# Weight units streamed in pairs as 16 KB rows, with four gate units at the end of the stream

**Trace summary.** The page is one execution under the profiler, slowest core; times in us unless marked ns, Lnnn a source line. Parts: engine busy times, 40 slices in busy tenths (PEclk is TensorE's granted clock), DMA queues, the critical chain, the costliest instruction groups (busy, mean ns, idle before and its releaser), DMA issues.

```text
span 849.8 us, 6792 instructions; the slowest of 8 cores (839.2 to 849.8 us)
## 1 busy us (share of the span) xinstructions
PE 674.1 (79%) x2528; PEld 410.8 (48%) x2528; DVE 563.5 (66%) x471; ACT 316.1 (37%) x327; POOL 5.0 (1%) x18
## 2 busy tenths in 40 slices
PE   7778986997898999695797758657787778787866
PEld 2533333377666774132464435334454545454543
DVE  3867765767486783228778776776666776666674
ACT  4241010131321210005464444535555575555653
POOL 1000000000000000000000000000000000000000
PEclk9778978898998999998789889889899999999999
DMA  9999999999999999999999999999999999999981
GB/s 282 340 346 349 330 336 349 345 320 340 344 344 331 339 345 347 334 343 342 345 337 335 347 342 342 335 343 341 344 338 340 339 343 338 337 340 342 340 307 45
DMA packets 39174, 281.04 MB, mean 331 GB/s; under 512 B 4387, under 2 KB 4515, under 8 KB 5158
## 3 DMA queue, kind: packets, MB, share of 16 engines
q1 hardware_dynamic: 38896, 279.82, 96.8%
q10 hardware_dynamic: 246, 0.79, 0.3%
HBM read 280.07 MB, written 0.52 MB: 330 GB/s over the span
## 4 chain that ended last, share of the span: by engine, by line
DMA 65%; PE 17%; DVE 9%; ACT 4%; SPq 2%; issue 1%; DVEq 0%; ACTq 0%
DMA raw<-w_ada 22%; DMA raw<-w_up 20%; DMA raw<-w_dn 20%; DVE acc L653 4%; DMA raw<-w_uk 4%; DVE split L832 3%; ACT split L518 3%; PE ps L1044 2%; SPq L332 2%; PE ps L1021 2%; PE ps L962 2%; PE ps L1057 2%; PE ps L984 1%; PE ps L1080 1%; PE ps L1133 1%
## 5 line engine op out<-in xcount | busy, mean ns | idle before, releaser
L832 DVE TENSOR_TENSOR split<-raw,split 128x2048 fp32r<-128x2048 f32 x111 | 253.8, 2291 | 123.4 <-ACT split L518 123.3
L518 ACT ACTIVATE split<-raw 128x2048 fp32r<-128x2048 f32 x111 | 211.6, 1911 | 175.0 <-DMA raw<-w_up 109.3
L653 DVE SCALAR_TENSOR_TENSOR acc<-raw,csil,acc 128x1024 f32<-128x1024 f32 x171 | 219.6, 1284 | 63.6 <-DMA raw<-w_ada 57.1
L1133 PE MATMUL ps<-split,small 128*128 128x512 f32 x256 | 105.8, 413 | 45.8 <-DVE split L832 45.6
L1133 PE MATMUL ps<-split,h_parts 128*128 128x512 f32 x192 | 90.3, 470 | 64.3 <-DVE split L832 61.3
L1134 PE MATMUL ps<-split,small 128*128 128x512 f32 x256 | 101.2, 395 | 0.0
L1133 PEld LDWEIGHTS ps<-split,h_parts 128*128 128x128 f32 x192 | 42.4, 221 | 96.6 <-issue 51.2
L1133 PEld LDWEIGHTS ps<-split,small 128*128 128x128 f32 x256 | 48.6, 190 | 74.7 <-issue 66.0
L1134 PE MATMUL ps<-split,h_parts 128*128 128x512 f32 x192 | 84.7, 441 | 0.0
L962 PE MATMUL ps<-raw,feat 128*128 128x512 f32 x128 | 64.6, 651 | 0.0
L1151 PE MATMUL ps<-raw,feat 128*64 128x512 f32 x128 | 58.4, 598 | 0.0
(11 more groups left out here) (172 smaller groups left out, 536.6 us busy)
## 6 DMA issues: line engine op xcount, KB each, us to landing
raw<-w_ada SPq DMA_DIRECT2D x95, 1024.0 KB, 31.6
raw<-w_up SPq DMA_DIRECT2D x64, 1024.0 KB, 33.9
raw<-w_dn SPq DMA_DIRECT2D x64, 1024.0 KB, 33.5
raw<-w_wo SPq DMA_DIRECT2D x16, 1024.0 KB, 28.5
raw<-w_uq SPq DMA_DIRECT2D x6, 1024.0 KB, 23.7
feat<-xt SPq DMA_DIRECT2D x4, 1024.0 KB, 11.5
raw<-w_cq SPq DMA_DIRECT2D x4, 1024.0 KB, 32.4
raw<-w_ckv SPq DMA_DIRECT2D x4, 1024.0 KB, 33.2
```

Of the source, the lines that this page charges most:

```text
L518: A(parts_of(x)[0], src, ACT.Copy).then_inc(hi_done, 1)
L653: op_ = V.scalar_tensor_tensor(out=to, in0=src[:, k], scalar=csil[:, 0, row:row + 1], in1=to, op0=ALU.mult, op1=ALU.add)
L832: V.tensor_tensor(low, src, high.bitcast(F32), ALU.subtract).then_inc(lo_done, 1)
L1133: M(o, st, low[:, cols], start=first, stop=False)
```

**Timings so far.**

- median of 3 runs: 847.7 us
- the profiled execution's own time: 851.6 us
- its span (slowest core; the others from 839.2): 849.8 us
- TensorE busy: 674.1 us, 79%
- VectorE busy: 563.5 us, 66%
- ScalarE busy: 316.1 us, 37%
- memory read: 280.07 MB, 330 GB/s over the span
- chain that ended last: DMA 65%, TensorE 17%, VectorE 9%, ScalarE 4%

**Task.**

```python
def squared_relu_mlp(h, w_up, w_down):            # 2048 x 8192, 8192 x 2048
    return jnp.square(jax.nn.relu(h @ w_up)) @ w_down

def sublayer(x, c_act, w_ada, b_ada, g_pre, g_post, fn):
    shift, scale, gate = jnp.split(c_act @ w_ada + b_ada, 3, axis=-1)
    h = rmsnorm(x, g_pre) * (1 + scale[:, None, :]) + shift[:, None, :]
    return x + gate[:, None, :] * rmsnorm(fn(h), g_post)

def reference(...):                               # x (1, 512, 2048) f32, one layer
    c_act = jax.nn.silu(c)
    x = sublayer(x, c_act, ada_w[0, 0], ada_b[0, 0], norm_pre[0, 0], norm_post[0, 0], mla_mixer)
    return sublayer(x, c_act, ada_w[0, 1], ada_b[0, 1], norm_pre[0, 1], norm_post[0, 1], squared_relu_mlp)
```

**Patch.** Where two neighbouring units in the stream are units `2n` and `2n+1` of kind `ada`, `up` or `dn`, they are loaded by one transfer of 2 MB into two neighbouring slots. The memory layout stays: the 256 rows of 8 KB of the two units are taken two at a time, as 128 rows of 16 KB. So one slot gets the even rows of both units and the other the odd rows. What is multiplied with such a weight is woven alike: the conditioning vector and two other small vectors by a 0/1 matrix on TensorE at the start (`pick`), the MLP's input as it is written (`x2n`), the hidden values as they are transposed, and the column sums of the second shift and scale. The last two `dn` units and the last two `ada` units stay single, but woven. The order is changed so that pairs start at even places, and the rope unit leaves the ring for a buffer of its own. `LATE` is 4, and three of the four late gates come ahead of the matmul that sums the squares (`sq_fold`) instead of one of three.

```diff
-LATE = 3
+LATE = 4
...
 def ada_after(kind, c):
-    if (kind, c) == STEPS[0] or kind == "dn" and c < 5:
-        return 2
-    return 1 if (kind, c) == ("dn", 5) else 0
+    return 2 if (kind, c) == STEPS[0] or kind == "dn" and c < 5 else 0
...
+def twins(u):
+    (kind, i), (other, j) = ORDER[u], ORDER[u + 1]
+    return kind in TWIN_KINDS and u % 2 == 0 and kind == other and i % 2 == 0 and j == i + 1
+
+TWIN_KINDS = ("ada", "up", "dn")
+SINGLES = [("dn", 4 * CHUNKS - 2), ("dn", 4 * CHUNKS - 1), ("ada", ADA_UNITS - 2), ("ada", ADA_UNITS - 1)]
+PAIR_AT = [u for u in range(len(ORDER) - 1) if twins(u) and ORDER[u] not in SINGLES]
+FIRST = {v: u for u in PAIR_AT for v in (u, u + 1)}
...
+    def woven(v, k, h):
+        return v.rearrange("p (i k q h) -> p i k q h", i=2, k=4, h=2)[:, :, k, :, h]
+    MOVED = ((C_C, KT, 2), (C_PRE + KT, KT, 4), (C_BIAS + SHIFT2, 2 * KT, 4))
...
         for u, x in enumerate(ORDER):
             if u >= RAW:
                 read(sp, ORDER[u - RAW])
-            src = units[x[0]][x[1]]
-            if x != HALVED:
-                sp.dma_start(raw[:, u % RAW, 0:src.shape[1]], src).then_inc(raw_full[u % RAW], 16)
+            if x == ("cq", 0):
+                sp.dma_start(rope_raw, units["rope"][0]).then_inc(rope_full, 16)
+            if u in PAIR_AT:
+                continue
+            kind, i = x
+            if kind in TWIN_KINDS:
+                both = units[kind][i - i % 2:i - i % 2 + 2].rearrange("i (q h) n -> (i q) (h n)", h=2)
+                src = both[:, i % 2 * UNIT:i % 2 * UNIT + UNIT]
...
+            elif u in FIRST:
+                s = FIRST[u] % RAW
+                sp.dma_start(raw[:, s:s + 2, :].rearrange("p s n -> p (s n)"), both).then_inc(raw_full[s], 16)
+            else:
+                sp.dma_start(raw[:, u % RAW, :], src).then_inc(raw_full[u % RAW], 16)
...
-        act.wait_ge(par_full, 16)
+        act.wait_ge(pick_out, 1)
         A(csil[:, 1, :], pcol[:, C_C:C_C + KT], ACT.Exp, scale=-1.0).then_inc(c_exp, 1)
...
+        pe.wait_ge(par_full, 16)
+        pe.wait_ge(consts, 2)
+        for first, n, k in MOVED:
+            to, src = (v.rearrange("p (m i k) -> p m i k", i=2, k=k) for v in (ps[:, 2, first:first + n], pcol[:, first:first + n]))
+            for h in (0, 1):
+                for i in (0, 1):
+                    op_ = M(to[OWN * i:OWN * i + OWN, :, h, :], pick[:, h, :], src[:, :, i, :], start=True, stop=True)
+        op_.then_inc(pick_ps, 1)
...
+            wave = up_rows[:, c % 2, :].rearrange("p (a q h) -> p a q h", a=2, h=2)
             for k in range(4):
-                op_ = M(ps[:, c % 2, k * OWN:(k + 1) * OWN], up_rows[:, c % 2, k * P:(k + 1) * P], two_eye[:], start=True, stop=True)
+                op_ = M(ps[:, c % 2, k * OWN:(k + 1) * OWN], wave[:, k // 2, :, k % 2], two_eye[:], start=True, stop=True)
...
-        late_gate(0)
+        for g in range(LATE - 1):
+            late_gate(g)
         pe.wait_ge(relu_done, CHUNKS)
         for h in (0, 1):
             pe.wait_ge(y_sq, 5 + h)
             op_ = M(ps[:, 0, 0:1], fold[:], stat[:, 32 + h:33 + h], start=h == 0, stop=h == 1)
         op_.then_inc(sq_fold, 1)
-        late_gate(1)
-        late_gate(2)
+        late_gate(LATE - 1)
```

More of the change, by code:

```diff
@@ L103, in weights @@
             if every and n % every == every - 1:
-                fill(1)
+                fill(2)
     for j in range(4):
-        fill(7 if j == 3 else 8)
-        if j == 0:
-            order.append(("rope", 0))
+        fill(8)
         order.extend((("cq", j), ("ckv", j)))
-    fill(1)
     fill(6)
-    weights("uq", 0, 6, 1)
-    weights("uk", 0, 4, 1)
+    weights("uq", 0, 6, 2)
+    weights("uk", 0, 4, 2)
     fill(8)
[L116 to L120, removed]
+    weights("uv", 0, 2)
+    fill(10)
+    order.extend((("uv", 2), ("wo", 0)))
     fill(4)
-    weights("wo", 0, 4, 2)
-    weights("uv", 3, 4)
-    weights("wo", 4, 16, 2)
+    weights("wo", 1, 3, 2)
+    order.extend((("wo", 3), ("uv", 3)))
+    weights("wo", 4, 16, 4)
     fill(2)
@@ L143 @@
 AT = {x: n for n, x in enumerate(ORDER)}
-NUMBER = {x: n for n, x in enumerate(x for x in ORDER if x[0] not in ("ada", "rope"))}
+NUMBER = {x: n for n, x in enumerate(x for x in ORDER if x[0] != "ada")}
+def twins(u):
[5 more added lines that the diff above has]
+FIRST = {v: u for u in PAIR_AT for v in (u, u + 1)}
+FULL = {}
+for u in range(len(ORDER)):
+    first = FIRST.get(u, u)
+    FULL[u] = (first % RAW, sum(1 for v in range(first % RAW, first + 1, RAW) if FIRST.get(v, v) == v))
 SPLITS = [x for x in ORDER if is_split(x)]
@@ L193, in trunk @@
     w_rope = work_p[:, 0:UNIT].rearrange("p (k m) -> p k m", k=KT)
+    rope_raw = work_p[:, UNIT:UNIT + 1024]
+    pick = latent[:, 0:2 * OWN].rearrange("p (h q) -> p h q", h=2)
     p_t = work_p[:].rearrange("p (k m) -> p k m", k=TT)
@@ L257, in trunk @@
     raw_full = [sem(f"raw_full{s}") for s in range(RAW)]
+    rope_full, pick_ps, pick_out = sem("rope_full"), sem("pick_ps"), sem("pick_out")
     half_full = [sem(f"half_full{k}") for k in (0, 1)]
@@ L283, in filled @@
     def filled(eng, x):
-        u = AT[x]
-        eng.wait_ge(raw_full[u % RAW], 16 * (u // RAW + 1))
-        return raw[:, u % RAW, :]
+        slot, count = FULL[AT[x]]
+        eng.wait_ge(raw_full[slot], 16 * count)
+        return raw[:, AT[x] % RAW, :]
     def used(eng, x):
@@ L298, in read @@
             eng.wait_ge(ada_step, 2 * ADA_BEFORE[x[1]] + 2)
-        elif x[0] == "rope":
-            eng.wait_ge(rope_out, 2)
         elif is_split(x):
@@ L329, in _ @@
                 read(sp, ORDER[u - RAW])
-            src = units[x[0]][x[1]]
-            if x != HALVED:
-                sp.dma_start(raw[:, u % RAW, 0:src.shape[1]], src).then_inc(raw_full[u % RAW], 16)
-            else:
+            if x == ("cq", 0):
[6 more added lines that the diff above has]
+                src = both[:, i % 2 * UNIT:i % 2 * UNIT + UNIT]
+            else:
+                src = units[kind][i]
+            if x == HALVED:
                 for k in (0, 1):
@@ L345, in _ @@
         G = nc.gpsimd
+        G.memset(pick, 0.0).then_inc(consts, 1)
+        pool.wait_ge(consts, 1)
+        G.affine_select(out=pick, in_=pick, compare_op=ALU.not_equal, fill=1.0, base=0,
+                        pattern=[[-1, 2], [-2, OWN]], channel_multiplier=1).then_inc(consts, 1)
         G.memset(ident[:], 0.0).then_inc(consts, 1)
@@ L351, in _ @@
         G.memset(mask_v.bitcast(F32), 0.0).then_inc(consts, 1)
-        pool.wait_ge(consts, 6)
+        pool.wait_ge(consts, 8)
         G.affine_select(out=ident[:], in_=ident[:], compare_op=ALU.not_equal, fill=1.0, base=0,
@@ L358, in _ @@
                         pattern=[[-1, P]], channel_multiplier=1).then_inc(consts, 1)
-        pool.wait_ge(consts, 9)
+        pool.wait_ge(consts, 11)
         G.affine_select(out=two_eye[:], in_=two_eye[:], compare_op=ALU.not_equal, fill=1.0, base=-OWN,
@@ L363, in _ @@
                         pattern=[[-1, P]], channel_multiplier=1).then_inc(consts, 1)
-        pool.wait_ge(consts, 11)
+        pool.wait_ge(consts, 13)
         G.affine_select(out=fold[:], in_=fold[:], compare_op=ALU.not_equal, fill=1.0, base=OWN,
@@ L393, in _ @@
         A(wide[:], ps[:, 7, :], ACT.Sqrt, bias=eps_col, scale=1.0 / D).then_inc(rms_sd, 1)
-        src = filled(act, ("rope", 0))[:, 0:1024].rearrange("p (k a e) -> p k a e", k=KT, a=2)
+        act.wait_ge(rope_full, 16)
+        src = rope_raw.rearrange("p (k a e) -> p k a e", k=KT, a=2)
         for d in (0, 1):
@@ L398, in _ @@
         act.wait_ge(mask_full, 16)
-        act.wait_ge(consts, 13)
+        act.wait_ge(consts, 15)
         A(mask_v[0:1, :], mask_row, ACT.Copy).then_inc(mask_done, 1)
@@ L619, in _ @@
         V.memset(ones[:], 1.0).then_inc(ones_done, 1)
+        dve.wait_ge(pick_ps, 1)
+        for first, n, _ in MOVED:
+            V.tensor_copy(pcol[:, first:first + n], ps[:, 2, first:first + n]).then_inc(pick_out, 1)
         dve.wait_ge(pos_full, 16)
         V.tensor_copy(pos_f, pos_row.bitcast(I32)).then_inc(pos_cast, 1)
+        dve.wait_ge(pick_out, 3)
         dve.wait_ge(c_exp, 1)
@@ L746, in _ @@
         dve.wait_ge(rot_read, 2)
-        dve.wait_ge(consts, 13)
+        dve.wait_ge(consts, 15)
         for r in range(4):
@@ L825, in _ @@
         for n in range(4):
-            V.tensor_scalar(x2n[:, blocks[n]], res[:, blocks[n]], stat[0:OWN, 50:51], None, ALU.mult).then_inc(xn2_done, 1)
+            V.tensor_scalar(x2n.rearrange("t (a h k i q) -> t a i k q h", a=2, h=2, k=4, i=2)[:, n // 2, n % 2],
+                            res[:, blocks[n]].rearrange("t (k q h) -> t k q h", k=4, h=2), stat[0:OWN, 50:51], None,
+                            ALU.mult).then_inc(xn2_done, 1)
         def lo(x):
@@ L919, in col_sum @@
             for i in range(8):
-                op_ = M(ps[:, sum_bank(a), i:i + 1], acc[:, a % 2, i * P:(i + 1) * P], ones[:, 0:1],
-                        start=a > 0, stop=a > 0 or i == 7)
```

(9 more changed lines are left out.)

**Outcome.** The edit cost 0.81% of the run time.

The changed kernel takes 857.02 us, the median of six runs (852.43 to 858.59), against 849.78 us for the kernel before, measured beside it (six runs, 847.07 to 856.78). The ratio is 1.0081, 95% interval 1.0053 to 1.0109: it is slower, by 0.8%. The ratio leaves out one of the six runs (857.18 us), in which the cores of one die had a lower granted clock, 0.84 to 0.85, and ran longer. The execution that was profiled was the shortest of the six, 852.43 us, with a span of 850.6 us on its slowest core, core 1. So this trace shows less of the loss than most executions have.

The account below looks back on a forecast made before the run. The prediction took the weight stream to bound the kernel. From 847.7 us it took 2.1 us off the tail and 2 to 3 us for a faster stream, nothing for a dry queue: 843 us, range 830 to 849.

Parts of the forecast that it names:

- an empty queue: Ring of 14 slots holding 43 us: longest slot wait 28.0 us, so no dry queue expected despite coarser pairs; nothing added.
- The strongest way to be wrong: Latent projection: coarser ring runs dry 3 us in each of four waits, no rate gain, about 858 us; slower given 0.10.
- The rate: Whole weight stream: 16 KB rows halve most packets; gain likeliest 2 to 3 us if time per packet has a fixed part.
- a tenth to an eighth of 19 us: Share taken as likeliest, as 2 to 3 us, of the bound from streaming at 349 GB/s everywhere.
- The fourth late unit: Tail behind the last dn unit: that unit comes 3.1 us earlier, a late gate costs TensorE 1.9 us, tail gains 2.1 us.
- The weaving: Small work for the interleaved rows, claimed to lie off the path; no time was put in the sum.
- the two gains together: Stream rate, 2 to 3 us, and the tail with a fourth late unit, 2.1 us, both expected to shorten the kernel.

**Why the prediction was wrong.**

**The main cause.** Pairs of `ada` units ahead of the MLP, in the new order of the stream, let its queue run empty near 290 us: on the slowest core the 16 DMA engines were busy for 0.78 of the 50 us from 270 to 320, so 11 us were lost there. In that order the first two `uv` units, `uv0` and `uv1`, stand side by side, and the next to want their two slots is one pair of `ada` units. It can't be issued before TensorE has read `uv1`; SyncE waits 30 us for that, and all that follows in the stream waits with it. The prediction was 843 us (830 to 849), faster; measured was 857.02 us, against 849.78 us for the kernel before (847.7 us with the three runs that the prediction started from). Four kernels that differ only in which transfers are paired settle it:

| pairs | us | ratio to before | DMA share 270 to 320 us, mean of 8 cores (lowest) | GB/s 440 to 800 us, mean of 8 cores |
|---|---|---|---|---|
| none | 849.33 | 0.9993 | 0.94 (0.88) | 339.5 |
| in the MLP | 849.05 | 0.9982 | 0.95 (0.86) | 342.2 |
| ahead of the MLP | 857.99 | 1.0082 | 0.83 (0.72) | 339.2 |
| both (the change) | 857.02 | 1.0081 | 0.90 (0.78) | 343.0 |
| (kernel before) | 849.78 | 1 | 1.00 (0.99) | 340.5 |

Pairs ahead of the MLP cost 8.7 us without the others (857.99 - 849.33) and 8.0 us with them (857.02 - 849.05). By the ratios, which allow for the kernel before as measured beside each, it is 0.9% and 1.0%, 7.6 and 8.4 us. In the MLP they are worth 0.3 to 1.0 us, which is within the intervals. On the slowest core of each profiled execution, the kernel with pairs ahead of the MLP has a share of 0.73 from 270 to 320 us, 0.27 x 50 = 13.5 us lost, and the one without pairs 0.88, 6.0 us. That is 7.5 of the 10.8 us between the spans of these two cores (859.9 and 849.1).

**The step that failed.** The prediction put an empty queue at nothing in its sum, for this reason: 14 slots hold 43 us of the stream, the longest wait for a slot was 28.0 us, so no dry queue. That took the waits of the kernel before as those of the kernel after. A wait is set by where a unit stands in the stream, and the change moved `uv1` from place 81 to 75. One of these six places is the rope unit's, which left the ring and is still loaded, so `uv1` comes 5 units or about 15.5 us earlier at 3.1 us per unit, while TensorE reads it no sooner. The longest wait for the multiplication with `uv` units went from 6.5 to 29.9 us on the slowest cores. The comparison with 43 us was wrong too: the ring is not full of outstanding transfers when a wait begins. In the changed kernel the last issue ahead of the wait ended at 270.9 us and the queue was all but empty from 292 us, so it held some 21 us. The latent projection, where the prediction looked for danger, also held SyncE for up to 30.0 us on that core and the queue lasted. The strongest way to be wrong that the prediction named put 3 us of dry queue at each of four waits there, and 858 us; that this is so near the measured 857.02 us is luck, as the time was lost at another place and in one piece.

**Why pairs make it worse.** Two slowest cores can be laid side by side, both with a granted clock of 0.81 from 270 to 320 us: core 4 of the kernel without pairs, and core 0 of the one with pairs ahead of the MLP. SyncE's issues on the first (start, us, issue), and then what the queue moved on each (packets, MB, share; first without pairs, then with) from the last issue ahead of the two slots until TensorE has read `uv1`:

```profile
266.72 0.33 SPq L364 DMA_DIRECT2D raw<-w_wo  x1
274.94 26.04 SPq L364 DMA_DIRECT2D raw<-w_ada  x4
...
q1 hardware_dynamic: 1359, 9.83, 89.2%
...
q1 hardware_dynamic: 661, 7.41, 64.5%
```

That stretch is as long with the pair as without: 32.7 us (273.25 to 305.96) and 32.6 us (267.05 to 299.67). Without pairs the slot of `uv0` is filled at 274.9 us, as soon as `uv0` is read, and only the next issue waits for `uv1`, 24.4 us. With a pair both wait, 32.6 us, so one unit less, 1.05 MB, goes out in between. And with pairs the queue held 1.4 MB less when the stretch began (7.4 against 8.8 MB); why, no run shows. Together that is 2.4 MB, some 7 us at 341 GB/s, as the two shares say. With the old order and no pairs the share is 1.00 on every core; with the new order and no pairs it is 0.94 as their mean, which doesn't show in the time (849.19 and 849.33 us). With all pairs kept and the `uv` units four places later the kernel took 849.09 us, 7.9 us less than the change. That edit put single transfers on the two slots, so it shows that the loss hangs on this spot, and not whether the place or the pair does more. Nor does a full queue there explain all of it: on that kernel's slowest core 8 us were lost a little later, from 320 to 380 us. No run had pairs in the old order.

**How much is lost goes with the granted clock.** Within the one profiled execution of the changed kernel, cores 0 and 1, which had a mean granted clock of 0.78 and 0.77 from 180 to 270 us, lost the most, and cores 4 and 6 with 0.83 nearly nothing (share 0.97 from 270 to 320 us). With pairs ahead of the MLP only it is the same: the four cores with 0.77 or 0.78 have shares of 0.72 to 0.80, the two with 0.82 and 0.83 have 0.93. The rows are the stretches of core 1 and then of core 4 of the changed kernel:

```profile
180.00:270.00 90.00, 85.21 (x449) 69.20 (x448) 59.98 (x73) 17.06 (x38) 0.00 (x0) 0.77 1.00 338
270.00:320.00 50.00, 50.00 (x266) 37.80 (x265) 35.28 (x44) 9.49 (x23) 0.00 (x0) 0.93 0.78 260
...
180.00:270.00 90.00, 89.73 (x523) 73.46 (x523) 64.65 (x80) 17.95 (x41) 0.00 (x0) 0.83 1.00 344
270.00:320.00 50.00, 50.00 (x228) 35.40 (x227) 37.56 (x42) 9.79 (x23) 0.00 (x0) 1.00 0.97 338
```

On cores 0 and 1 the wait for `uv1` was 30 us, on the six others 25 to 26. A slower TensorE reads `uv1` later, and the wait grows: that is a reading of these cores, and no run set the clock. It isn't the wait alone, either: cores 3 and 5, with 0.81 and 0.80, waited 25 us like cores 2 and 7, and had shares of 0.91 and 0.89 where those had 0.96. The clock alone doesn't do it: in the kernel before, core 6 had 0.80 from 180 to 270 us and a full queue behind it, and with the four late gates alone four cores had 0.79 from 270 to 320 us and a share of 0.99 to 1.00. With all pairs and the `uv` units four places later, all eight cores had 0.78 or 0.79 from 180 to 270 us and a share of 0.99 to 1.00 behind it. Whether the new order lowers the clock is open: the five kernels with it show 0.79 to 0.81 as the mean of their cores there, the three with the old order 0.84 to 0.89, one profile each.

**Where the mechanism was right.** The rate was put at 2 to 3 us of gain. In the MLP, rows of 16 KB bring 342.2 and 343.0 GB/s, where the kernel before has 340.5: 0.5 to 0.7%, 1.8 to 2.6 us of the 360 us from 440 to 800 (against 339.2 and 339.5 with woven single rows, 0.8 to 1.1%). Ahead of the MLP no gain shows: from 20 to 260 us the changed kernel has 339.5 GB/s as the mean of its cores, the kernel before 339.8. The prediction's working is a little off, as a tenth to an eighth of 19 us is 1.9 to 2.4 us. The Trainium skill, "DMA: Bandwidth & Descriptors", "Why small descriptors are slow (HBM only)", puts the fixed part of a packet at about 3 cycles, 27% of one of 256 bytes; a gain of 0.5 to 1.1% from doubling 8 KB agrees with a fixed part that small. The Trainium skill, "HBM Reference", "Specifications (TRN2)", says that two cores that stream share a memory domain, at about 358 GB/s each; the 339 to 343 GB/s here lie 4 to 5% under that, and no run here tells memory from engines as the limit.

The fourth late unit was put at 2.1 us; alone it brought 2.4 us by the ratio (848.44 us, 0.9972, 0.9945 to 1.0000) and 1.6 us by the medians. The weaving was put at nothing: with it, the old order, no pairs and four late gates the kernel took 849.19 us, and with the four late gates alone 848.44, less apart than the intervals are wide.

**Why the two gains together show so little.** With pairs in the MLP both should be there, 4 to 5 us, and the kernel with pairs there only took 849.05 us, a ratio of 0.9982 or 1.5 us. The chain of the changed kernel at its end shows the gates no longer waiting for the stream, but for the `dn` work ahead of them:

```profile
831.79 2.29 DVE split L871
...
838.12 5.30 PE ps L1275 x24
843.42 0.54 PE ps L1285 x4
843.96 1.89 PE ps L1275 x8
```

The first three gates run in one piece of 5.30 us behind the last product, and the sum of squares, whose inputs were ready at 841.1, waits for them until 843.4. All three kernels with pairs in the MLP end with the three gates in one piece, on every core; with four late gates and single transfers there it is two to four of the eight cores. On the slowest core of the kernel with the four late gates alone, the first two were done before the third unit had landed at 835.84, and only the third stood ahead of the sum of squares. My reading is that units which land in twos are split later, so that the last product comes late; no run measured how much of the missing time this takes.

**What to carry to other kernels.**

Before a ring is loaded in larger pieces or another order, list for each slot when its unit is read and which issue wants the slot next; the waits of the old order say nothing of the new one. Compare each such wait with what is really outstanding when it begins (7.4 MB here, some 21 us), not with the size of the ring. Where packets are already 8 KB and the queue is always fed, doubling them was worth about 1% of the stretch at most here, and one spot where the queue ran empty for some 10 us cost more than that.

**What was not expected of the hardware.**

In one execution of the changed kernel, a core with a mean granted clock of 0.77 from 180 to 270 us had a DMA share of 0.78 from 270 to 320 us, and a core with 0.83 had 0.97. That is 0.19 x 50 = 9.5 us of the 16.6 us between their spans (850.6 and 834.0; in the kernel before the cores lie 10.6 us apart). The kernel is bound by its stream nearly everywhere, and still the cores where TensorE's clock was lower lost time at the memory. That the clock did it, through slots that came free later, is argued from the cores of two executions, and no run set the clock.
